# A regrouped memory stage, new slot lifetimes, an earlier split of k 0 and two stores in a fused decoder layer

### What does this kernel compute?

```python
def reference(x, mem, ...):                       # x (1, 512, 2048), mem (1, 256, 2048), DEPTH = 1, float32
    for l in range(DEPTH):
        a = rmsnorm(h, norm_mix[l])
        h = h + hybrid_mixer(a, w_in[l], sinks[l], gain_a[l], gain_b[l], gain_c[l], w_out[l])
        mem_n = rmsnorm(mem, norm_mem[l])
        h = h + memory_cross_attn(rmsnorm(h, norm_xattn[l]), mem_n, wq[l], wk[l], wv[l], wo[l])   # 4 heads of 128
        h = h + swiglu(rmsnorm(h, norm_ffn[l]), w_gate[l], w_up[l], w_down[l])                    # D_FF = 5632
    return rmsnorm(h, norm_final)

def hybrid_mixer(a, w_in, ...):
    qa, ka, va, qb, kb, vb, qc, kc, vc = split(a @ w_in)       # 32 heads of 64: 8 A, 8 B, 16 C
    # A: sliding window of 128 with sinks; B: block-sparse; C: dilated mixture; all with ALiBi
    y = concatenate([rmsnorm(oa, gain_a), rmsnorm(ob, gain_b), rmsnorm(oc, gain_c)])
    return y @ w_out
```

### What was edited?

The memory stage is regrouped: mk, mv and out units alternate, mk 2 comes ahead of the four xq units and mk 3 behind them. The last four attentions are hosted one unit earlier and use PSUM banks 0 and 1, which ScalarE and VectorE empty after out 7. The values of the last C heads get a slot of their own, the memory rows are loaded later, and several slots join the ring earlier. The memory squares are summed in halves by additions. On ScalarE and VectorE the key norm and the copies of the B values stand at unit va, behind the split of k 0, and no longer at the last v unit ahead of it. The output leaves in two stores on two queues.

```diff
-    plan += [("mk", 0), ("mk", 1), ("out", 12), ("mk", 2), ("out", 13), ("mk", 3), ("out", 14)]
-    plan += [("mv", 0), ("out", 15), ("mv", 1)] + [("xq", i) for i in range(4)] + [("mv", 2), ("mv", 3)]
+    plan += [("mk", 0), ("out", 12), ("mv", 0), ("out", 13), ("mk", 1), ("out", 14), ("mv", 1), ("out", 15)]
+    plan += [("mk", 2)] + [("xq", i) for i in range(4)] + [("mk", 3), ("mv", 2), ("mv", 3)]
...
-BESIDE[AT["xq", 1]] = BESIDE.pop(AT["mv", 2])
...
-HOST.update({AT["mk", n - FIRST_C1]: n for n in range(FIRST_C1, ATTENTIONS)})
+HOST.update({AT["v", V_C1, 3]: 12, AT["mk", 0]: 13, AT["mv", 0]: 14, AT["mk", 1]: 15})
 HOST_OF = {n: v for v, n in HOST.items()}
-SCORES_AT = {(v, 1 if n < FIRST_B else 0): n for v, n in HOST.items()}
-TURN_AT = {(v, 2 if FIRST_B <= n < FIRST_C1 else 3): n for v, n in HOST.items()}
+SCORES_AT = {(HOST_OF[n], 1 if n < FIRST_B or n == 13 else 0): n for n in range(ATTENTIONS)}
+TURN_AT = {(HOST_OF[n], 3 if n < FIRST_B or n == 12 else 2): n for n in range(13)}
+TURN_AT.update({(AT["out", n - 1], 3): n for n in range(13, ATTENTIONS)})
 MIX_AT = {(AT["q", 1, n], 3): n for n in range(FIRST_B)}
 MIX_AT.update({(HOST_OF[n], 3): n for n in range(FIRST_B, FIRST_C1)})
-MIX_AT.update({(HOST_OF[n + 1], 0): n for n in range(FIRST_C1, ATTENTIONS - 1)})
-MIX_AT[AT["out", 14], 3] = ATTENTIONS - 1
+MIX_AT.update({(AT["mk", 0], 1): 12, (AT["mv", 0], 0): 13, (AT["mk", 1], 0): 14, (AT["mv", 1], 0): 15})
+
+OUTPUTS_AT = {v: n for (v, _), n in MIX_AT.items() if n >= FIRST_C1}
...
-MEM_AT = {AT["v", V_C1, i]: i for i in range(4)}
-MEM_NORM_AT = AT["mk", 3]
-C_NORM_AT = AT["out", 15]
-
-N_KEY, N_BA, N_MEM, N_C, N_H1, N_H2 = range(1, 7)
+AB_DONE_AT = AT["out", 7]
+MEM_AT = {AT["v", V_C1, 2]: 0, AT["v", V_C1, 3]: 1, AT["mv", 0]: 2, AT["mv", 1]: 3}
+
+N_KEY, N_BA, N_C, N_MEM, N_H1, N_H2 = range(1, 7)

 SLOTS = 25
 A_HI, A_LO = (0, 1, 2, 3), (4, 5, 6, 7)
+VALUES_C1 = A_LO[0]
...
-SLOT_FREE[VALUES_B] = AT["out", 14] + 1
-SLOT_FREE[VALUES_C] = AT["mv", 0] + 1
-SLOT_FREE[HI_SLOTS[0]] = SLOT_FREE[HI_SLOTS[1]] = SLOT_FREE[KEY_SLOT] = AT["mv", 3] + 1
+SLOT_FREE[VALUES_B] = AT["mk", 1] + 1
+SLOT_FREE[VALUES_C] = AT["out", 8] + 1
+SLOT_FREE[VALUES_C1] = AT["mv", 1] + 1
+SLOT_FREE[KEY_SLOT] = AT["mv", 2] + 1
+for _u in (AT["mv", 2], AT["mv", 3]):
+    SLOT_FREE[HI_SLOTS[SPLIT_AT[_u] % HI]] = _u + 1
...
+        def store(engine, b, signal):
+            engine.dma_start(out[b], y[:, b, :]).then_inc(signal, 16)
...
-            for b in range(2):
-                sp.wait_ge(y_done[b], 1)
-                for half in range(2):
-                    t = 2 * b + half
-                    sp.dma_start(out[:, quarter(t)], y[half_rows(half), b, :]).then_inc(out_stored, 16)
-            sp.wait_ge(out_stored, 64)
+            sp.wait_ge(y_done[1], 1)
+            store(sp, 1, stored_by_sp)
+            sp.wait_ge(stored_by_sp, 16)
+            sp.wait_ge(stored_by_act, 16)
...
@@ ScalarE @@
-                if step == ("v", V_B, 3):
+                if step == ("va", 0):
                     root(N_KEY, (rstd_key, ps[:, 7, :]), (rstd_col, ps[:, 6, :KEY_BLOCKS]), features=D_MODEL)
                     use_table_of(ACT.Exp)
                     copy_values(V_B)
...
+                if step == ("out", 15):
+                    root(N_C, (rstd_c, ps[:, 1, 0:1]), features=D_MODEL // 2)
...
+            act.wait_ge(y_done[0], 1)
+            store(act, 0, stored_by_act)
...
@@ VectorE @@
-                if v in HOST:
+                if v in HOST and HOST[v] < FIRST_C1:
...
-                if step == ("mv", 1):
+                if step == ("xq", 0):
                     for b in range(2):
                         add_part(0, b, b)
                 if v in BESIDE:
                     split_lo(BESIDE[v])
+                if v in OUTPUTS_AT:
+                    outputs(OUTPUTS_AT[v])
+                if v in HOST and HOST[v] >= FIRST_C1:
+                    softmax(HOST[v])
                 if v in HOST:
                     n = HOST[v]
                     if n + 1 < ATTENTIONS and n + 1 != FIRST_B:
                         queries(n + 1)
                     if FIRST_C1 < n + 1 < ATTENTIONS:
                         keys_lo(n + 1)
-                    outputs(n)
+                    if n < FIRST_C1:
...
+                if step == ("mv", 1):
+
+                    dve.wait_ge(out_copied, ATTENTIONS)
+                    settle(nc.vector.tensor_tensor(grid(probs, OWN), heads[:, 8:16, :], heads[:, 8:16, :], ALU.mult))
+                    settle(nc.vector.reduce_sum(rstd_now, probs.rearrange("p (k n) -> p n k", n=OWN), AX_X))
+                    nc.vector.tensor_copy(rstd_last, rstd_now).then_inc(tok_squared, 1)
+                if v in MEM_AT:
+                    i = MEM_AT[v]
+                    for two in range(2):
+                        dve.wait_ge(mem_squared, 2 * i + two + 1)
+                        if i or two:
+                            for t in range(2):
+                                last = nc.vector.tensor_tensor(mem_sum, mem_squares[:, t, :], mem_sum, ALU.add)
+                                if t == 0:
+                                    settle(last)
+                        else:
+                            last = nc.vector.tensor_tensor(mem_sum, mem_squares[:, 0, :], mem_squares[:, 1, :], ALU.add)
+                        last.then_inc(mem_summed, 1)
+                        dve.wait_ge(mem_summed, 2 * i + two + 1)
+                        for t in (2 * two, 2 * two + 1):
+                            k = 4 * i + t
+
+                            dve.wait_ge(mem_hi_done, k + 1)
+                            nc.vector.scalar_tensor_tensor(mem_lo[i][:, t, :], mem_raw[i][:, t, :],
+                                                           gain[:, G_MEM + k:G_MEM + k + 1],
+                                                           mem_hi[i][:, t, :].bitcast(F32), ALU.mult, ALU.subtract)\
+                                .then_inc(mem_lo_done, 1)
...
@@ VectorE @@
-                if step == ("v", V_B, 3):
+                if step == ("va", 0):
                     invert(N_KEY, rstd_col, rstd_key)
                     copy_values(V_B)
-                if step == ("va", 0):
                     dve.wait_ge(w_used, v + 1)
                     nc.vector.tensor_copy(chunk[:, 1, :2 * P], ps[:, 4, :2 * P]).then_inc(va_copied, 1)
                     dve.wait_ge(va_turned, 1)
...
+                if v == AB_DONE_AT:
+                    act.wait_ge(w_used, v + 1)
+                    nc.scalar.activation(ab_part[0], ps[:, 0, :], ACT.Copy).then_inc(ab_by_act, 1)
...
@@ TensorE @@
-                    if step == ("mv", 1) and t >= 2:
+                    if step == ("mk", 2) and t == 0:
+                        pe.wait_ge(tok_squared, 2)
+                        pe.wait_ge(out_copied, ATTENTIONS)
+                        mm(ps[:, 1, 0:1], rstd_tok[:, :], ones[:, 0:1], start=True, stop=True).then_inc(norm_summed, 1)
+                    if step == ("mk", 2) and t >= 2:
                         turn_part(0, t - 2, t - 2)
-                    if step == ("mv", 2) and t == 0:
+                    if step == ("mk", 3) and t == 0:
                         turn_x_queries()
-                    if step == ("mv", 2) and t == 3:
+                    if step == ("mv", 2) and t == 2:
                         x_scores()
-                    if step == ("mv", 3) and t == 2:
+                    if step == ("mv", 3) and t == 1:
                         x_turn()
...
-    out = nc.dram_tensor("out", (OWN, D_MODEL), F32, kind="ExternalOutput").ap()
+    out = nc.dram_tensor("out", (2, P, WIDE), F32, kind="ExternalOutput").ap()
```

More of the change, by code:

```diff
@@ L237, in build @@
         values_c = grid(slot(VALUES_C, 0, 3 * WIDE, raw=True), WIDE)
+        values_c1 = grid(slot(VALUES_C1, 0, 3 * WIDE, raw=True), WIDE)
         v_a = grid(slot(VALUES_C, 3 * WIDE, 2 * P, raw=True), P)
@@ L253, in build @@
         squares = bias
-        mem_sum, mem_part = squares_sum[:, :MEM_LEN], squares_sum[:, MEM_LEN:]
+        mem_squares = grid(chunk[:, 1, :], MEM_LEN)
+        mem_sum = squares_sum[:, :MEM_LEN]
+        ab_part = [chunk[:, 0, :], own[:, 0:8, :].rearrange("p a n -> p (a n)")]
         km_hi, km_lo = grid(slot(KEY_SLOT, 0, 2 * WIDE), MEM_LEN), grid(slot(KEY_SLOT, 2 * WIDE, 2 * WIDE), MEM_LEN)
@@ L310, in build @@
         y_done = [sem("y_done_act"), sem("y_done_dve")]
-        dve_step, out_stored = sem("dve_step"), sem("out_stored")
+        dve_step = sem("dve_step")
+        stored_by_act, stored_by_sp = sem("stored_by_act"), sem("stored_by_sp")
+        ab_by_act, ab_by_dve = sem("ab_by_act"), sem("ab_by_dve")
         def rows_of(head):
@@ L328, in block_of @@
         def block_of(group, b):
-            return (values_b if group == V_B else values_c)[:, b, :]
+            return (values_b, values_c, values_c1)[group][:, b, :]
         def values(n):
@@ L333, in values @@
                 return v_a
```

(102 more changed lines are left out.)

### Where does the old version spend its time?

How to read it: one execution, slowest core, us unless ns; L and a number is a source line. 1 busy time by engine, 2 the same in 40 slices (tenths; PEclk the granted TensorE clock), 3 DMA queues, 4 the chain that set the end, 5 groups by cost and what they waited for, 6 DMA issues and landing times.

```text
span 789.4 us, 9351 instructions; the slowest of 8 cores (785.2 to 789.4 us)
## 1 busy us (share of the span) xinstructions
PE 663.7 (84%) x4044; PEld 448.9 (57%) x4044; DVE 217.2 (28%) x380; ACT 171.4 (22%) x276; POOL 9.2 (1%) x22
## 2 busy tenths in 40 slices
PE   4997999999999999999989996666676666666675
PEld 3887777788778888887746653232333232323331
DVE  4845244334534337457531000000000000000000
ACT  5743332322332244444321000000000000000011
POOL 0000000000000000000000000000000000000000
PEclk9999999999999999999999999999999999999999
DMA  8994955453888537998999999999999999999995
GB/s 228 301 335 172 313 203 187 165 186 124 283 268 284 182 142 240 344 339 263 324 340 345 346 328 338 349 343 348 329 344 344 344 338 340 337 350 344 327 342 157
DMA packets 35947, 227.29 MB, mean 288 GB/s; under 512 B 4417, under 2 KB 4673, under 8 KB 9921
## 3 DMA queue, kind: packets, MB, share of 16 engines
q1 hardware_dynamic: 34882, 223.54, 84.4%
q0 software_dynamic: 1024, 3.15, 1.3%
HBM read 226.15 MB, written 0.52 MB: 287 GB/s over the span
## 4 chain that ended last, share of the span: by engine, by line
PE 51%; DMA 38%; DVE 1%; ACT 1%; issue 0%; ACTq 0%
DMA raw<-stream 38%; PE ps L1075 10%; PE ps L952 9%; PE ps L954 9%; PE ps L953 9%; PE ps L1090 7%; PE ps L1001 1%; PE ps L1116 1%; PE ps L1119 1%; PE ps L1118 1%; PE ps L979 1%; PE ps L1210 0%; PE ps L1271 0%; DVE slot L673 0%; PE ps L1152 0%
## 5 line engine op out<-in xcount | busy, mean ns | idle before, releaser
L1075 PE MATMUL ps<-raw,own 128*64 128x256 f32 x1728 | 207.7, 386 | 74.9 <-DMA raw<-stream 74.2
L1075 PEld LDWEIGHTS ps<-raw,own 128*64 128x64 f32 x1728 | 122.0, 137 | 157.7 <-DMA raw<-stream 91.1
L952 PE MATMUL ps<-slot 128*128 128x512 f32 (+2 forms) x432 | 162.6, 376 | 15.1 <-DVE slot L667 10.6
L954 PE MATMUL ps<-slot 128*128 128x512 f32 (+2 forms) x432 | 158.4, 367 | 0.0
L953 PE MATMUL ps<-slot 128*128 128x512 f32 (+2 forms) x432 | 158.4, 367 | 0.0
L1090 PE MATMUL ps<-raw 128*64 128x512 f32 x352 | 93.2, 602 | 25.5 <-DMA raw<-stream 25.4
L952 PEld LDWEIGHTS ps<-slot 128*128 128x128 f32 x432 | 82.4, 191 | 34.3 <-issue 18.9
L789 DVE TENSOR_TENSOR raw<-ps,rstd_tok 128x512 f32<-128x512 f32 x11 | 7.6, 692 | 325.8 <-PE ps L1210 325.8
L954 PEld LDWEIGHTS ps<-slot 128*128 128x128 f32 x432 | 82.3, 190 | 10.7
L953 PEld LDWEIGHTS ps<-slot 128*128 128x128 f32 x432 | 82.4, 191 | 9.6
L612 ACT ACTIVATE raw<-ps 128x512 f32<-128x512 f32 x11 | 6.6, 597 | 303.8 <-PE ps L1075 303.8
(11 more groups left out here) (145 smaller groups left out, 379.1 us busy)
## 6 DMA issues: line engine op xcount, KB each, us to landing
raw<-stream SPq DMA_DIRECT2D x200, 1024.0 KB, 32.4
raw<-stream SPq DMA_DIRECT2D x24, 256.0 KB, 15.4
raw<-x_keys SPq DMA_DIRECT2D x3, 1024.0 KB, 14.9
raw<-mem SPq DMA_DIRECT2D x4, 512.0 KB, 5.7
raw<-bias_table POOLq DMA_DIRECT2D x8, 192.0 KB, 6.2
raw<-x_keys SPq DMA_DIRECT2D x4, 256.0 KB, 7.0
raw<-bias_table POOLq DMA_DIRECT2D x4, 256.0 KB, 2.9
raw<-x_own SPq DMA_DIRECT2D x1, 512.0 KB, 14.5
```

The source lines that it names most:

```text
L952: mm(out, l_hi, r_hi, start=start, stop=False)
L954: return mm(out, l_lo, r_hi, start=False, stop=stop)
L1075: last = mm(ps[half_rows(half), bank, first:first + HALF], own[:, k, :], ring(v, raw=True)[:, cols], start=k == 0, stop=k == KT - 1)
```

### How fast was the old version?

| what | value |
|---|---|
| time, median of 3 runs | 797.33 us (794.91 to 797.7) |
| the profiled execution | 791.17 us, of which the slowest core's span is 789.4 us |
| spans of the eight cores | 785.2 to 789.4 us |
| PE busy | 663.7 us (84%) |
| PE weight load busy | 448.9 us (57%) |
| VectorE, ScalarE busy | 217.2 us (28%), 171.4 us (22%) |
| read from HBM | 226.15 MB, 287 GB/s over the span |
| chain that ended last | PE 51%, DMA 38%, DVE 1%, ACT 1% |

### Faster or slower?

Run time went down by 0.65%.

The kernel after takes 792.05 us (median of 5 runs, 791.24 to 792.39), beside 797.41 us for the kernel before on the same chip: ratio 0.9935, 95% interval 0.9915 to 0.9954, so about 5.2 us faster. The experiments ran on two chips. On the first the kernel before takes 791.65 us, on the second 797.53 us, and the profile before comes from an execution of 791.17 us; so times are compared only as ratios to the kernel before on the same chip, and traces by what happens inside them. A time is the median of all executions, a ratio is taken from the fast ones alone (in some, the cores of one die show a lower clock and take longer), and a gain given beside a ratio is worked out from the ratio.

What follows compares the result with a forecast made beforehand. TensorE was taken to bound the kernel up to about 460 us, the weight stream after that. Gains of 3.5 + 3.3 + 1.6 = 8.4 us took 797.3 to about 789; forecast 789.0 us, between 785.0 and 794.0.

Steps and rivals of the forecast that it cites:

- The early split is handed on to the end: At unit k 0, splitting before the reciprocal lets TensorE start earlier; 3.5 us won, passed on through slot releases.
- The memory stage gives back the DMA idle time of 3.3 us around 360 us: In the memory stage, alternating long and short units frees slots earlier, so nearly all 3.3 us of DMA idling is won.
- A new wait ahead of the first xq unit costs nothing while the ring is deep: Before the first xq unit, a new 2 to 3 us wait behind mk 3's split on VectorE costs no time.
- The stores end 1.6 us earlier: At the kernel's end, two issues on two queues instead of four on one put the last some 1.6 us earlier.
- The way to the other side: Interleaved stage: work queued ahead of four late attentions' softmax stalls TensorE over 12 us, about 801 us; slower given 0.04.

### Why was the prediction right in its direction and range, and wrong in its sum?

The change made the kernel about 5.2 us faster (797.41 to 792.05 us, ratio 0.9935). 789.0 us were forecast, within 785.0 to 794.0, as a sum of three gains: 3.5 us at unit k 0, 3.3 us in the memory stage, 1.6 us at the stores. The main cause of the outcome is the first alone: with only the split of k 0 moved ahead of the key norm, the kernel before took 786.17 us beside 791.65 (ratio 0.9933, interval 0.9919 to 0.9947, by which it is 5.3 us), as much as the whole change gives. The regrouped memory stage, the larger part of the code, works against it: alone it made the kernel 3.2 us slower (1.0041, 1.0028 to 1.0054). That the time came within the range is in part luck: the first term was 1.8 us too small, which hid a part of the 6.5 us by which the second was too large.

- **The early split is handed on to the end: right, and mis-sized.** It was argued that a TensorE that is early in the first part frees ring slots early and so moves the whole stream. It does: TensorE reached the memory stage 4.9 us earlier, a core had loaded 1.8 MB more by 440 us, which at 341 GB/s is 5.3 us, and 5.3 us were measured. The term was 3.5 us, because some 2 us of waiting were to come back inside k 0, where transposes need a copy that now stands behind the reciprocal. Only 0.55 us came back, and without that item the sum is right: 3.95 + 1.5 - 0.55 = 4.9 us. The 1.5 us are the clock: behind the wait of 3.95 us it was 0.61 over 4 us (0.72, then 0.50), and now it is 1.00 there. The Trainium skill's page "TensorE: Matmul & The Clock Gate", in Part 1, has the array run at 1.2 in place of 2.4 GHz once it has been idle. This case agrees, here and again behind the wait in mk 0 (0.50 from 325 to 331 us).

- **The memory stage gives back the DMA idle time of 3.3 us around 360 us: wrong, and in its sign.** The step that failed is the reading of the ring alone: slots come free after fewer units, so the stream has nothing more to wait for. That holds in counts of units and not in time, for TensorE took 83.3 us from mk 0 to the mix of the cross-attention, where it had taken 73.7. Its largest new wait, 3.9 us where it was 0.7, is inside the first memory unit: ScalarE copies the values of the last C heads out of a PSUM bank that this unit writes, and the change put the squares and splits of memory rows, in step with VectorE, ahead of that copy. The halved clock behind it took more. With both engines' copies put ahead of the memory rows the kernel took 789.87 us, beside 793.22 for the kernel after on the same chip. So this one order costs some 3.35 us, or between 2 and 4, as the granted clock differed between the two as well. The forecast gain was then there: the DMA idle time from 320 to 380 us fell to 0.6 us, where it was 3.5 in the kernel after and 3.3 before the change. But a second stall, of 3.5 us between 380 and 440 us, stood behind it.

- **A new wait ahead of the first xq unit costs nothing while the ring is deep: not borne out.** The wait itself is smaller than the 2 to 3 us forecast (1.5 us, where there was none), but the ring was not deep enough for what stands around it. In every kernel with the new order the DMA engines were idle for 2.6 to 3.8 us between 380 and 440 us, where they were for at most 0.2 in the kernels with the old one, and with the copies put first this stayed. There the order is mk 3, mv 2, mv 3 in a row, three long units behind the xq units where there were two, and mv 2 has a new wait of 2.1 us for its split: the low part waits for ScalarE's high part, and that for the split of the queries, which comes behind reciprocals of 1.75 and 0.55 us and the scaling of the xq rows on VectorE. A part of the stall goes with the clock behind that wait: with the copies first, the one core that kept 1.00 there was idle for 1.2 us, the seven at 0.81 to 0.91 for 3.0 to 4.8. How much the row of long units, the wait on xq and the wait on mv 2 each make was not tried apart and stays open.

- **The stores end 1.6 us earlier: right in sign, too large.** Four stores on one queue were to become two on two, the last one issued 1.6 us earlier. The two stores alone gave 0.7 us (0.9991, 0.9982 to 1.0001). Only the issue times were counted. They gave 1.9 us, but the distance from the first issue to the end of the span fell only from 4.6 to 3.5 us, since a store of 256 KB takes 2.7 to 3.1 us to land and one of 128 KB 2.3.

- **The way to the other side** was named as stalls of TensorE in the interleaved stage by work queued ahead of what it needs, at 801 us. In kind that came about, with 9.6 us more of TensorE's time. It needed no softmax, and it did not turn the result: alone the stage cost 3.2 us, less than the 5.3 that the early split gave. That the ring held the rest of the 9.6 us back from the stream fits this, but was not shown apart.

### What carries over to other kernels?

When a weight stream ends up as the bound, ask how much has been loaded when its last interruption ends. A TensorE wait far ahead of that can be worth its full length (4.9 us earlier at the start gave 5.3), even 700 us before the end and with the stream as the limit of the last third. Closer to it, less of it can count: a memory stage longer by 9.6 us cost 3.2. When units are regrouped, go through each engine's program at the seam and see what now stands ahead of the copy that frees a PSUM bank, on every engine that shares the copy: moving only one of the two halves moved the wait to a later place in the same unit and did not remove it. And count slot lifetimes in microseconds of the units between them, not in units.

### What did the runs show that was not expected?

- A wait of 3.9 us of TensorE was followed by 6 us at half clock in mk 0; behind two waits of 1.0 and 2.5 us the clock was 0.83 over 10 us; and behind 1.0 us alone it stayed at 1.00. Behind the same wait of 2.1 us ahead of mv 2 it stayed at 1.00 in some cores and executions and fell in others (0.59 over 4 us), and there TensorE took 1.6 us longer to the mix.
- The same kernel before takes 791.65 us on one chip and 797.53 us on another. In the stretch from 500 to 760 us, where the stream is the bound, the trace before shows 341 GB/s and the trace after 339 GB/s, with all DMA engines busy in both.
- On four cores of the kernel after the granted clock was 0.81 from 380 to 400 us and 0.79 to 0.80 from 380 to 500. In the same kernel with ScalarE's copy first, on the chip with 791.65 us, no core was below 0.91 from 380 to 400. What this costs no run takes apart; in the trace after, those four cores needed 84.9 to 86.1 us for the memory stage, the other four 82.4 to 83.5.
